# A norm's statistics on TensorE without the dummy products between them

**Trace summary.** The page is one execution under the profiler, slowest core; times in us unless marked ns, Lnnn a source line. Parts: engine busy times, 40 slices in busy tenths (PEclk is TensorE's granted clock), DMA queues, the critical chain, the costliest instruction groups (busy, mean ns, idle before and its releaser), DMA issues.

```text
span 2728.9 us, 29947 instructions
## 1 busy us (share of the span) xinstructions
PE 2414.6 (88%) x11364; PEld 1775.1 (65%) x11364; DVE 1184.1 (43%) x2098; ACT 846.9 (31%) x1585; POOL 816.0 (30%) x464
## 2 busy tenths in 40 slices
PE   7899777788998888999788899999997669999997
PEld 4688444357754444578557688887796547788885
DVE  1441676642335655154553552432305762533342
ACT  1322333322333333134411332322324442332231
POOL 0221221122212222034153244443243213344441
PEclk8899999888899999999678899999998779999998
DMA  5111111122100000123002133332231002233331
GB/s 218 55 55 47 55 55 55 55 73 90 47 23 1 1 1 14 49 81 95 3 1 63 54 95 98 93 100 82 61 94 44 24 16 85 62 101 93 100 88 52
DMA packets 259699, 168.83 MB, mean 62 GB/s; under 512 B 5616, under 2 KB 246871, under 8 KB 258407
## 3 DMA queue, kind: packets, MB, share of 16 engines
q1 hardware_dynamic: 255888, 157.31, 19.5%
q0 software_dynamic: 2192, 8.45, 1.0%
q10 hardware_dynamic: 1479, 1.17, 0.1%
HBM read 164.77 MB, written 2.14 MB: 61 GB/s over the span
## 4 chain that ended last, share of the span: by engine, by line
PE 71%; DVE 15%; issue 7%; ACT 3%; POOL 2%; DMA 1%; ACTq 0%; DVEq 0%; SPq 0%; POOLq 0%
PE ps L341 16%; PE ps L343 16%; PE ps L342 16%; PE ps L528 4%; PE ps L416 3%; PE ps L368 3%; DVE MX L426 3%; DVE PB L472 2%; PE ps L809 2%; PE ps L494 2%; PE ps L1196 2%; DVE SQ L1837 1%; POOL WL L1085 1%; PE ps L375 1%; PE ps L1124 1%
## 5 line engine op out<-in xcount | busy, mean ns | idle before, releaser
L1085 POOL TENSOR_TENSOR WL<-raww,WH 128x1024 fp32r<-128x1024 f32 (+1 forms) x239 | 575.2, 2410 | 1135.7 <-ACT WH L296 1106.4
L341 PE MATMUL ps<-HH,WH 128*128 128x512 f32 (+1 forms) x1368 | 536.1, 392 | 32.5 <-DVE HL L1848 17.0
L342 PE MATMUL ps<-HL,WH 128*128 128x512 f32 (+1 forms) x1368 | 523.7, 383 | 0.0
L343 PE MATMUL ps<-HH,WL 128*128 128x512 f32 (+1 forms) x1368 | 523.1, 382 | 0.0
L341 PEld LDWEIGHTS ps<-HH,WH 128*128 128x128 f32 x1368 | 261.5, 191 | 108.2 <-issue 25.2
L472 POOL TENSOR_SCALAR PB<-PB,RCP 128x640 f32<-128x640 f32 (+2 forms) x80 | 151.7, 1906 | 559.6 <-DVE RCP L463 559.6
L443 ACT ACTIVATE PB<-ps,NB 128x256 f32<-128x256 f32 (+5 forms) x256 | 168.1, 657 | 481.1 <-DVE NB L428 258.5
L342 PEld LDWEIGHTS ps<-HL,WH 128*128 128x128 f32 x1368 | 262.8, 192 | 49.1 <-issue 3.6
L343 PEld LDWEIGHTS ps<-HH,WL 128*128 128x128 f32 x1368 | 262.4, 192 | 49.4
L296 ACT ACTIVATE WH<-raww 128x1024 fp32r<-128x1024 f32 (+1 forms) x239 | 245.2, 1032 | 154.2 <-PE ps L343 147.9
L494 PE MATMUL ps<-ident,PB 128*128 128x128 f32 x952 | 181.0, 312 | 110.9 <-DVE PB L472 96.3
(11 more groups left out here) (249 smaller groups left out, 3678.9 us busy)
## 6 DMA issues: line engine op xcount, KB each, us to landing
raww<-in_ffn_w_up SPq DMA_DIRECT2D x88, 512.0 KB, 3.8
raww<-in_ada_w SPq DMA_DIRECT2D x32, 512.0 KB, 3.7
raww<-in_ffn_w_down SPq DMA_DIRECT2D x32, 448.0 KB, 3.7
raww<-in_odd_w_in SPq DMA_DIRECT2D x24, 512.0 KB, 3.7
raww<-in_even_w_in SPq DMA_DIRECT2D x21, 512.0 KB, 3.8
raww<-in_a_w_in SPq DMA_DIRECT2D x20, 512.0 KB, 3.8
raww<-in_ffn_w_down SPq DMA_DIRECT2D x16, 512.0 KB, 3.9
ADA<-in_ada_w SPq DMA_DIRECT2D x6, 1024.0 KB, 10.3
```

Of the source, the lines that this page charges most:

```text
L341: nc.tensor.matmul(out, lh, rh, start=start and k == ks[0], stop=False)
L342: nc.tensor.matmul(out, lh, rl, start=False, stop=False)
L343: ins = nc.tensor.matmul(out, ll, rh, start=False, stop=stop and k == ks[-1])
L1085: nc.gpsimd.tensor_tensor(lo, raw_slot(k), hi.bitcast(F32), ALU.subtract).then_inc(*split_lo.mark(k))
```

**Starting point.**

| what | value |
| --- | --- |
| time, median of 3 runs | 2728.86 us (2728.67 to 2734.88) |
| the profiled execution's own time | 2730.68 us |
| its span in the profile | 2728.9 us |
| mean granted TensorE clock | 0.923 |
| TensorE busy | 2414.6 us, 88% |
| VectorE busy | 1184.1 us, 43% |
| ScalarE busy | 846.9 us, 31% |
| the chain that ended last, share of TensorE | 71% |
| line 368 in it, statistics | 2% |
| line 375 in it, dummy products | 1% |
| line 375, TensorE | 116 matmuls, 36.3 us beyond overlap, median 377 ns |

**Computes.**

```python
def rms_norm(x, w):
    xf = x.astype(F32)
    y = xf * lax.rsqrt(jnp.mean(xf * xf, axis=-1, keepdims=True) + EPS)
    return (y * w.astype(F32)).astype(x.dtype)

# second_block
    for layer in range(DEPTH):
        ...
        y = rms_norm(h, nw[0])
        y = even_mixer(...) if layer % 2 == 0 else odd_mixer(...)
        h = h + rms_norm(y, nw[1])
        y = conv_ffn(rms_norm(h, nw[2]), ...)
        h = h + rms_norm(y, nw[3])
```

**Modification.** The function of the dummy products and its calls are removed, with the claim of their bank. The squares, the statistics and everything behind them stay. As a claimed bank is one step of the ring, all banks behind each of the four stages move by one.

```diff
-        def keep_warm(pe, n):
-
-            for _ in range(n):
-                nc.tensor.matmul(ps[:, values[("bank", "warm")], :], identb[:, :], maskb[:, :], start=True, stop=True)
-
         def norm_stats(pe, st, nk, nt, which):
-            if nk == 8 and st != "n0":
-                claim(pe, lin_bank("warm"))
             for k in range(nk):
-                if nk == 8 and st != "n0":
-                    keep_warm(pe, 3 if k else 8)
                 norm_stat(pe, st, k, nk, nt, which)
```

**Estimate beforehand.** The four stages' serial statistics were taken to bound the end, running at 1.2 GHz without dummies. Statistics +1.7, +1.6, +1.6 and -0.1 us, plus spreading +0.5 and 3 x 0.9, made +8 us: 2737 us, range 2724 to 2744.

**Effect.** About level: a run takes 0.34% more time than it did.

The changed kernel took 2745.5 us, median of 8 runs (2736.28 to 2751.07). The kernel before, run beside it, took 2736.51 us, median of 8 (2728.67 to 2740.57). The ratio is 1.0034, 95% interval [1.0018, 1.0051]: slower by about 9 us, and clear of noise. The kernel before alone spans 12 us from run to run, more than the change is worth, so times are compared by their ratio to the kernel before, and traces stage by stage.

What follows compares the result with a forecast made beforehand.

Steps and rivals of the forecast that it cites:

- s00: First of four norm-statistics stages; dummies there delay the first block by over a microsecond, so its statistics were forecast at -0.1 us.
- the cold block: In the four stages, one block's statistics at 1.2 GHz without dummies: estimated 1.58 us, against 1.46 with dummies.
- The statistics alone do not hold the clock: In the four stages, bare statistics would leave TensorE at 1.2 GHz, as in the first norm, 0.19 us a matmul.
- A block's statistics at 1.2 GHz, estimated at 1.58 us: In each stage, eight matmuls at 0.198 us a block; statistics +1.7 us in s12, +1.6 each in s02 and s10.
- Spreading product +3.2 us: Product behind each stage's statistics also runs cold, 2.1 us to the first gain: +0.5 in s12, 0.9 in three others.
- Nothing lost behind the stage: Products after the spreading product start at 1.2 GHz but VectorE paces them at 1.38 us a block: no change expected.
- Banks: Banks rotate by one less in each stage, which may move a few waits either way; no size given.
- The other side, about 2716 us: Clock rises or holds under bare statistics; VectorE paces; stages end 2.5 us earlier, s00 5; faster by over 0.3%: 0.10.

**Why the prediction was right in its mechanism and wrong in its level.**

**The main cause.** The statistics of the four norms now run at 1.2 GHz instead of 2.4, and cost more by that than the dummy products did. In the kernel before, 8 dummy products ahead of the first block raised TensorE's clock and 3 between the blocks held it; the granted clock of stage s02 was 1.00 from 1517.8 to 1531.4 us, and 0.50 in the same stretch after. That the clock is what counts, one kernel shows within itself: with two dummies between the blocks in place of three the clock fell in mid-stage, and a block's statistics went from 0.79 to 1.50 us. The statistics took 25.7 us of the chain in the four stages together, and take 4 x 13.80 = 55.2 us. That loss of 29.5 us stands against 31.6 us of dummies that left the chain, so the trade looks even, but two more terms follow from it. TensorE now waits for VectorE's first block and its square, 10.1 us in the four stages, which the 8 dummies ahead used to cover. And the product that spreads the result runs at 1.2 GHz, 0.95 + 0.88 + 0.83 + 0.51 = 3.2 us. The sum, 29.5 - 31.6 + 10.1 + 3.2, is 11.2 us; in s00 0.95 us came back (below), and 10.3 are left. Read directly, as the shift of the same VectorE instructions across the four stages, the loss is 10.4 us, beside a measured ratio of 1.0034, 9 us.

**Level of the time: wrong.** The forecast of 2737 us (range 2724 to 2744) took the 2728.9 us of the kernel before as its base, the median of three runs. In eight runs the same kernel took 2736.51 us, and 2736.51 + 8 = 2744.5 us is where the forecast's own sum would have stood; 2745.5 was measured. The step that failed is the base, taken as known: two of the three runs lay at the low end of what this kernel does, 2728.67 to 2740.57 us, though the third, 2734.88, already showed a spread near the size of the forecast change. The range, 7 us above the forecast, left no room for that. The difference of 8 us was close to the measured 9 in part by luck, as two errors in it partly cancelled (the cold block and s00, below).

**"The statistics alone do not hold the clock": right.** It was read from the first norm, which never had dummies and fell to 0.50 in mid-run. With the 8 dummies ahead kept and none between the blocks, the clock of s02 rose to 1.00, fell again in the same stage, and the last five blocks took 8.71 us. With no dummies at all it never rose: 0.50 throughout the statistics of all four stages. In the Trainium skill, the page "TensorE: Matmul & The Clock Gate", section "What's actually happening", describes a gate with these two levels that is set by how busy TensorE has been. The traces agree on the two levels, 0.50 and 1.00; but in the kernel without dummies 13.60 us of one-column matmuls in a stretch of 13.60 us, busy by the profile's count, did not raise it.

**A block's statistics at 1.2 GHz, estimated at 1.58 us: too low.** This is the term of the sum that was mis-sized. It came from 0.19 us a matmul, 21 counted in a 4 us window of the first norm, and from twice the 0.79 us a block at 2.4 GHz. The window's count includes matmuls that began before it; the trace of before has the same 21 as one row (start, us, what):

```profile
35.72 4.62 PE L368 MATMUL ps<-oned,SQ 128*128 128x1 f32 x21
```

The last of them takes 0.35 us, so the starts lie (4.62 - 0.35) / 20 = 0.213 us apart, and the pace of a bare row, one with no dummies in it, could have been read before the change. In the changed kernel the bare row takes 13.80 / 64 = 0.216 us, 1.73 us a block. Doubling 0.79 falls short for another reason: with dummies between, at the same 1.2 GHz, a block's share of the chain is 1.50 us. About 0.2 us a block seems to be hidden behind the dummies, which no run isolated. The sum had 7 x 1.58 + 1.84 = 12.9 us for a stage and 13.80 were measured; the wait for the first weight load was 0.1 us shorter than allowed for. That makes 0.8 us too little a stage, 3.3 us in all four: the statistics of s02 ended 2.4 us later where 1.6 had been forecast, and those of s00 0.7 us later where -0.1 had been. Less the 0.95 us that came back in s00, this is what parts the forecast of 8 us from the 10.4 us in the traces.

**Spreading product +3.2 us: right.** From its start to the start of VectorE's first scaling (the gain) it is 2.11 us in each stage, against 1.16 to 1.60 before.

**Nothing lost behind the stage: right in three stages, in s00 something was won.** At either clock VectorE sets the pace of the first seven blocks of the next projection, 1.38 us each. In s00 0.95 us even came back. VectorE's first low part stands there beside GpSimd's split of the weights; kernel before:

```profile
1166.20 2.35 POOL L1085 TENSOR_TENSOR WL<-raww,WH 128x1024 fp32r<-128x1024 f32 x1 [90.74 <-ACT WH L296]
...
1167.43 1.67 DVE L1846 TENSOR_TENSOR HL<-SQ,HH 128x512 fp32r<-128x512 f32 x1
```

and the same pair after, where VectorE comes later and meets only the split's end:

```profile
1166.93 2.35 POOL L1076 TENSOR_TENSOR WL<-raww,WH 128x1024 fp32r<-128x1024 f32 x1 [91.41 <-ACT WH L296]
...
1169.10 0.72 DVE L1837 TENSOR_TENSOR HL<-SQ,HH 128x512 fp32r<-128x512 f32 x1
```

The Trainium skill's page "SBUF — State Buffer", section "Who interferes with whom", says that a VectorE instruction with two inputs in SBUF contends with a GpSimd instruction that reads SBUF. Both are such instructions, and 1.67 us beside the split against 0.72 us behind it agree with that; no run isolated it.

**Banks: no effect on the stages.** With the dummies out but their bank still claimed, every bank as before, the kernel took 1.0035 of the time before [1.0019, 1.0050], and all four stages agreed with the changed kernel to 0.01 us.

**The other side, about 2716 us, did not come about.** It needed the clock to rise or hold under bare statistics, those without dummies between. Even with the 8 dummies ahead kept, and only the products between the blocks taken out, it held in s02 for three blocks of eight, and the kernel took 1.0026 of the time before [1.0012, 1.0041].

**What to carry to other kernels.**

Products that compute nothing can be worth their time where a chain of small TensorE work follows a wait, and the profile tells it: compare the granted clock of the stretch with and without them, and the mean time of the real instructions in it. They come in two parts, a burst that raises the clock and a filling that holds it, and here they paid only together. Two half measures cost more than none: 3 between without the burst 1.0163 of the time before, the burst with 2 between 1.0077, none 1.0034. The burst alone, 1.0026 [1.0012, 1.0041], was not told apart from none. When the expected change is a third of a per cent, see first how far the kernel's own runs lie apart, and forecast the difference and the level apart from one another.

**What the runs showed of the hardware that I had not expected.**

- Three dummies a block held 2.4 GHz in the kernel before, and the same three a block, without the 8 ahead, never raised the clock from 1.2 GHz in the 17.9 us that they and the statistics filled (0.50 from 1528.5 to 1546.4 us in s02). What holds the higher level need not reach it.
- From three dummies a block to two the clock no longer held: it fell from 1.00 to 0.50 just after 1527 us in s02, and the stages took 17.0 us more in sum than with three, against 10.4 without any dummies.
- One-column statistics show as a busy TensorE in the profile (13.60 of 13.60 us) while the granted clock stays at 0.50. The busy share of the profile alone does not tell the clock.
- TensorE's total busy time rose when 116 matmuls were removed: 2414.6 to 2421.0 us, and 2415.9 to 2427.3 in a second profile of each kernel.
